# Moving the sum of the gated branches from GpSimd to VectorE in a two-layer diffusion trunk

## The diff under test

For the branches i > 0, VectorE itself adds the product in `gated` to `merged`, right behind the product and after waiting for it by its own counter `drained`. GpSimd's branch of the plan that did the addition is taken out. The counter `merged_done` is now counted up by VectorE. The product's own wait for the buffer of `gated` stays in the code.

```diff
@@ VectorE, step "gate"
                         dve.scalar_tensor_tensor(dst, th[:, n % 2, :], 1.0, ps_br[:, 0:T], ALU.add, ALU.mult).then_inc(drained, 1)
+                        if i:
+                            dve.wait_ge(drained, at + 1)
+                            if a:
+                                dve.wait_ge(merged_done, a)
+                            dve.tensor_tensor(merged[:, n, :], merged[:, n, :], dst, ALU.add).then_inc(merged_done, 1)
@@ GpSimd, mix
-                    elif step[0] == "gate" and step[1]:
-                        _, i, n, _ = step
-                        a = 3 * C * l + C * (i - 1) + n
-                        pool.wait_ge(drained, p.n0 + FUSED0 + C * i + n + 1)
-                        if a:
-                            pool.wait_ge(merged_done, a)
-                        pool.tensor_tensor(merged[:, n, :], merged[:, n, :], gated[:, n % 2, :], ALU.add).then_inc(merged_done, 1)
```

## The program it belongs to

```python
branches = (from_heads(a_o), from_heads(b_o), c_o, from_heads(d_o))
gates = jax.nn.sigmoid(gate_in.reshape(B, L, N_BRANCH, D_MODEL))
merged = gates[:, :, 0] * (branches[0] @ lp['w_branch'][0])
for i in range(1, N_BRANCH):
    merged = merged + gates[:, :, i] * (branches[i] @ lp['w_branch'][i])
return merged @ lp['w_out'], ctx_out
```

## Baseline

| | value |
|---|---|
| median of 3 runs (lowest to highest) | 2063.63 us (2062.28 to 2065.17) |
| profiled execution, its own time | 2058.96 us |
| its span | 2057.1 us |
| granted TensorE clock, mean | 0.98 |
| PE busy | 1945.5 us (95%) |
| DVE busy | 1440.2 us (70%) |
| ACT busy | 787.5 us (38%) |
| POOL busy | 332.9 us (16%) |
| chain that ended last | PE 83%, DVE 10%, ACT 4%, issue 2%, DMA 1% |

### One profiled run, no edit

One profiled execution on the slowest core, in us unless ns is written; L12 is line 12 of the kernel. 1 busy time (PEld: TensorE's weight loads), 2 busy tenths in 40 slices (PEclk: granted clock), 3 DMA queues, 4 the chain that ended last, 5 costly groups with the idle time before them and its releaser, 6 DMA issues.

```text
span 2057.1 us, 28940 instructions
## 1 busy us (share of the span) xinstructions
PE 1945.5 (95%) x11000; PEld 1864.7 (91%) x11000; DVE 1440.2 (70%) x2290; ACT 787.5 (38%) x1301; POOL 332.9 (16%) x295
## 2 busy tenths in 40 slices
PE   6999998999879999999999999989997899999998
PEld 6999997778768999999999999978886799999998
DVE  7888889566664567888888888865656555674444
ACT  3323235334333254332353333542444324533333
POOL 2301014210002221010131110321000121210002
PEclk9999999999989999999999999989999899999999
DMA  7767664232212236666575666432322223543332
GB/s 304 256 229 229 226 218 138 87 105 90 77 52 90 98 129 205 215 202 206 169 244 193 200 197 209 153 100 80 108 78 73 69 91 103 192 158 130 125 123 82
DMA packets 82830, 310.07 MB, mean 151 GB/s; under 512 B 9460, under 2 KB 10922, under 8 KB 81952
## 3 DMA queue, kind: packets, MB, share of 16 engines
q1 hardware_dynamic: 80064, 298.77, 43.4%
q0 software_dynamic: 2656, 9.85, 1.5%
HBM read 305.70 MB, written 2.88 MB: 150 GB/s over the span
## 4 chain that ended last, share of the span: by engine, by line
PE 83%; DVE 10%; ACT 4%; issue 2%; DMA 1%; SPq 0%; POOL 0%; DVEq 0%; ACTq 0%; POOLq 0%
PE bank L1463 46%; PE ps_att L1463 26%; PE ps_br L1463 2%; DVE lo L864 1%; PE ps_att L1712 1%; PE ps_att L1703 1%; ACT hi L612 1%; PE ps_o L1730 1%; DVE tiny L1248 1%; ACT pr L795 1%; DVE pr L1272 1%; DVE areaO L984 1%; DVE areaG L1299 1%; DVE pr L1269 1%; DVE areaE L1283 1%
## 5 line engine op out<-in xcount | busy, mean ns | idle before, releaser
L612 ACT ACTIVATE hi<-raw 128x1024 fp32r<-128x1024 f32 (+1 forms) x396 | 432.5, 1093 | 595.8 <-PE bank L1463 328.6
L864 DVE TENSOR_TENSOR lo<-raw,hi 128x1024 fp32r<-128x1024 f32 (+1 forms) x396 | 529.1, 1337 | 116.1 <-ACT hi L612 115.3
L1463 PE MATMUL bank<-h_hi,hi 128*128 128x384 f32 (+1 forms) x1536 | 544.2, 354 | 18.9 <-POOL h_lo L1372 8.7
L1463 PE MATMUL bank<-h_lo,hi 128*128 128x384 f32 (+1 forms) x1536 | 525.1, 342 | 0.0
L1463 PE MATMUL bank<-h_hi,lo 128*128 128x384 f32 (+1 forms) x1536 | 524.8, 342 | 0.0
L1463 PEld LDWEIGHTS bank<-h_hi,hi 128*128 128x128 f32 x1536 | 296.0, 193 | 49.6 <-issue 34.0
L1463 PEld LDWEIGHTS bank<-h_lo,hi 128*128 128x128 f32 x1536 | 296.1, 193 | 1.3
L1463 PEld LDWEIGHTS bank<-h_hi,lo 128*128 128x128 f32 x1536 | 295.3, 192 | 0.0
L1463 PE MATMUL ps_att<-h_hi,hi 128*128 128x386 f32 (+1 forms) x736 | 248.8, 338 | 1.1 <-DVE lo L864 1.1
L1463 PE MATMUL ps_att<-h_hi,lo 128*128 128x386 f32 (+1 forms) x736 | 248.5, 338 | 0.0
L1349 POOL TENSOR_TENSOR g_lo<-areaF,g_hi 128x384 f32 x88 | 107.6, 1223 | 870.7 <-ACT g_hi L691 870.7
(11 more groups left out here) (255 smaller groups left out, 2613.7 us busy)
## 6 DMA issues: line engine op xcount, KB each, us to landing
raw<-w_main SPq DMA_DIRECT2D x332, 512.0 KB, 4.0
areaM<-w_ada SPq DMA_DIRECT2D x134, 512.0 KB, 3.3
raw<-w_fused SPq DMA_DIRECT2D x64, 640.0 KB, 3.9
areaG<-w_ada SPq DMA_DIRECT2D x7, 512.0 KB, 12.3
areaO<-c_rep SPq DMA_DIRECT2D x3, 1024.0 KB, 6.1
areaE<-bias POOLq DMA_DIRECT2D x2, 1024.0 KB, 6.2
x<-x_in SPq DMA_DIRECT2D x1, 1536.0 KB, 9.1
areaE<-w_ada SPq DMA_DIRECT2D x3, 512.0 KB, 15.4
```

Of the source, the lines that this page charges most:

```text
L612: act.activation(hi[:, slot, 0:width(base)], raw[:, slot, 0:width(base)], ACT.Copy).then_inc(hi_ready, 1)
L864: dve.tensor_tensor(lo[:, slot, 0:w], raw[:, slot, 0:w], hi[:, slot, 0:w].bitcast(F32), ALU.subtract).then_inc(lo_ready, 1)
L1463: last = pe.matmul(dst, wt[:, slot, w], ac[:, c, 0:cols], start=c == 0 and k == 0, stop=c == chunks - 1 and k == 2)
```

## Timing with the edit

Run time stayed within half a per cent, down by 0.3%.

| | before | after |
|---|---|---|
| median, 20 runs each (lowest to highest) | 2065.16 us (2058.04 to 2069.87) | 2058.49 us (2053.70 to 2064.52) |
| ratio after/before, 95% interval | | 0.997 (0.9957 to 0.9983) |
| profiled execution, its own time | 2058.96 us | 2054.28 us |
| its span; mean granted clock | 2057.1 us; 0.980 | 2052.0 us; 0.982 |

The changed kernel is faster by 0.3%, 6.7 us between the medians (the interval is 3.5 to 8.9 us). The forecast was 2063.3 us, 2059.5 to 2066.0.

What follows compares the result with a forecast made beforehand. The prediction took TensorE, busy 95% of the span, as the bound. Per layer, -0.15, +0.6, -0.4, even and -0.2 us summed to about -0.15 us, -0.3 us for both layers, giving 2063.3 us, between 2059.5 and 2066.0.

Steps and rivals of the forecast that it cites:

- within 0.2%: Forecast outcome for the whole kernel: time changes by no more than 0.2% either way; chance 0.86.
- an addition costs time only where TensorE waits for VectorE: Each layer's attention stretch after the gates begin, and last gate to output product; elsewhere VectorE's additions cost nothing.
- VectorE's price: Behind gates in VectorE's chain: each added addition costs 0.6 us, including the wait for its own product.
- GpSimd's addition slows the VectorE operation beside it: Right behind gates: the engines hinder each other, small operation 0.23 to 0.99 us, subtraction 0.56 to 1.36 us.
- The step behind the last gate: Last gate to output product: addition costs 0.6 us, second low part gets 0.84 us shorter, so -0.2 us a layer.
- The sum: All terms in the attention stretch and behind the last gate: about -0.15 us a layer, -0.3 us for both.

## Review

### Why the prediction missed

The forecast was 2063.3 us and "within 0.2%"; 2058.49 us was measured, ratio 0.997. The main cause of the measured gain is TensorE's granted clock: over 62 runs of the kernel before its mean was 0.9773, over 27 runs of the changed kernel 0.9803. The clock is either at 2.4 or at 1.2 GHz, so twice the missing share times the span is the time at the lower level: 93.6 us a run before, 81.0 us after. Busy TensorE loses half of it, so 12.6 us less of it is worth up to 6.3 us. The means of the two kernels, 2064.5 and 2058.2 us, differ by 6.3 us. The slope of time against clock inside the kernels (1.9 us for 0.001) gives 5.7 us of them to the clock and leaves 0.7 ± 0.4 us; a single slope fitted to all kernels (1.7) leaves 1.2 us. The traces say the same without a slope: of the 5.1 us between the two profiled spans, 4.5 us are in TensorE's busy time for the same 11000 matmuls, and 0.6 us in its idle time (111.6 and 111.0 us).

- That an addition costs time only where TensorE waits for VectorE: this held for the waits. TensorE's waits in the mixing block of a layer sum to 26.4 us before and 26.5 us after.
- VectorE's price, 0.6 us for an addition in its chain: right, 0.60 us measured (from the product to the operation behind it 1.07 us instead of 0.47); TensorE's longest wait grew from 7.2 to 7.8 us by it. With nobody adding, TensorE waits 2.6 us less in a layer than in the changed kernel, and at equal clock the kernel is 6.1 us faster.
- That GpSimd's addition slows the VectorE operation beside it: shown. A small operation went from 0.99 to 0.23 us and a subtraction from 1.36 to 0.55 us; with GpSimd adding idly beside the changed kernel they are at 0.59 and 1.18 us again, and the time is at that of the kernel before, 2065.3 against 2064.5 us in the mean. Reciprocals were not slowed (2.92 us for three of them in all three traces). The Trainium skill, in "GPSIMD Engine Reference", section Specifications, says that GpSimd's SBUF interfaces are shared with VectorE and that instructions with two SBUF inputs, or in a two-port performance mode, contend; the trace agrees, with a two-input subtraction slowed by 0.81 us. The small operation was held by 0.76 us and reads only one tensor; in which mode it ran, no run here shows.
- The step behind the last gate, forecast as -0.2 us: TensorE's two waits of 1.7 and 0.4 us became one of 2.3 us, so +0.1 us. The second low part was indeed slow, but the first one, delayed by the addition, took its place as the limit. This term was wrong in sign, by 0.3 us a layer.
- The sum, -0.3 us for both layers: close for what it counted. At equal clock the changed kernel is 0.7 ± 0.4 us faster, and four kernels in which VectorE adds for none, one, two or all three of the branches lie 1.9 us apart there, so less than that isn't told from nothing. With TensorE's gaps filled by idle products in both kernels, their clocks agree (0.9832 and 0.9834) and the changed kernel is 0.9 ± 1.3 us slower, so no gain is seen.

The failed step is that this sum was taken for the whole change. It has no term for the granted clock, though the page showed it at 0.98 in the mean, and its range was only -3.8 to +2.7 us around the point, beside three runs that lay within 3 us. In the term's place, the runs showed a mean clock higher by 0.003, worth 5.7 us. Twenty runs of the same kernel before spread over 11.8 us. A page on this belongs here: "TensorE: Matmul & The Clock Gate" in the Trainium skill, Part 1, warns that the count of slow products varies from run to run of one kernel; the 62 runs before agree, with clocks from 0.974 to 0.981 and times that follow them (2068.6 us in the mean at 0.974, 2059.3 us at 0.981).

What stays open is why the clock is higher. It isn't the length of TensorE's waits alone: those are equal before and after, and with GpSimd's idle additions put only beside TensorE's steady work, where no wait changed, the clock was 0.9788 and not 0.9803. With them put only into the attention stretch, where they lengthen the waits by 1.6 us a layer, it was 0.9786. In the two traces the gain doesn't follow the additions either: of 5.1 us, 3.5 us came in the second layer's gates, 1.8 us in the stretch between the two layers' gates, which is the same but for the last addition, and only 0.3 us in the first layer's gates (behind the second layer's 0.9 us were lost again). Every kernel in which GpSimd adds behind gates, and whose gaps aren't filled, had a mean clock from 0.977 to 0.979; the two in which it doesn't had 0.980 and 0.9815. Whether that is GpSimd's own work, or where in time it moves TensorE's gaps, no run here tells.

### What to carry to other kernels

A change that leaves TensorE's summed waits alone can still move the time by 0.3% through the granted clock, in a kernel whose TensorE idles for 1 to 8 us a dozen times a block. Record the granted clock of every run, and compare kernels at equal clock before crediting a change with its own mechanism; one trace of each is not enough. Work moved from GpSimd to VectorE has two prices, the added operation and the freed neighbours, and here they cancelled to about 1 us.

### What the runs showed of the hardware

- The time moved by 1.7 to 1.9 us for 0.001 of mean granted clock inside a kernel. Over the nine traces with the same 11000 matmuls TensorE's busy time goes from 1941.0 us at 0.982 to 1953.5 us at 0.976, 2.1 us for 0.001. A missing 0.001 is 4.1 us of the span at the lower level; work done all through them would lose half, 2.1 us. So most of the time at the lower level falls on work, not on TensorE's gaps.
- GpSimd's addition stretched VectorE's 128x2 operation from 0.23 to 0.99 us and a 128x384 subtraction from 0.55 to 1.36 us, by 0.76 and 0.81 us: the cost is a hold of up to 0.8 us, not a slower rate in proportion to the operation's size.
- The time of a run exceeds its span by 2.25 to 2.29 us in the mean in the kernels where GpSimd adds behind no gate, by 2.13 us where it adds behind the third and fourth branch's gates beside the changed kernel, and by 1.80 to 1.84 us in all others. What this half microsecond outside the span is wasn't looked into; it takes a part of the changed kernel's gain back.
